# Gate blocks and grouped-product blocks in turns, and the order of long and short matmuls in narrow units

**Profile.** One profiled execution on the slowest core, in us unless ns is written; L12 is line 12 of the kernel. 1 busy time (PEld: TensorE's weight loads), 2 busy tenths in 40 slices (PEclk: granted clock), 3 DMA queues, 4 the chain that ended last, 5 costly groups with the idle time before them and its releaser, 6 DMA issues.

```text
span 2123.6 us, 27451 instructions
## 1 busy us (share of the span) xinstructions
PE 2048.9 (96%) x11048; PEld 1759.0 (83%) x11048; DVE 1438.9 (68%) x1845; ACT 964.8 (45%) x1226; POOL 8.0 (0%) x19
## 2 busy tenths in 40 slices
PE   6987899999999999999999999999999999999998
PEld 6876788888888888888878887787888888888886
DVE  5999874765555555555567665657476888888754
ACT  4433354544434444344445455445444454554542
POOL 0000000000000000000000000000000000000000
PEclk9999999999999999999999999999999999999999
DMA  6554456476565665656645655656656544545573
GB/s 221 170 156 142 149 191 226 146 237 192 188 191 189 188 196 185 192 189 185 194 136 183 189 185 170 210 165 215 193 180 193 162 150 159 169 155 163 166 261 109
DMA packets 305855, 384.20 MB, mean 181 GB/s; under 512 B 11673, under 2 KB 237209, under 8 KB 303936
## 3 DMA queue, kind: packets, MB, share of 16 engines
q1 hardware_dynamic: 305536, 382.22, 56.4%
q10 hardware_dynamic: 192, 0.23, 0.0%
HBM read 378.20 MB, written 4.19 MB: 180 GB/s over the span
## 4 chain that ended last, share of the span: by engine, by line
PE 82%; DVE 12%; issue 2%; ACT 2%; DMA 1%; SPq 0%; POOL 0%; DVEq 0%; POOLq 0%; ACTq 0%
PE job_banks L451 32%; PE job_banks L453 16%; PE job_banks L490 10%; PE job_banks L492 10%; PE job_banks L491 10%; DVE wide_rows L1165 4%; DVE weights_low L1082 4%; PE aux_banks L670 2%; DMA raw_weights<-in_w_in 1%; ACT weights_high L733 1%; DVE value L1098 1%; PE aux_banks L527 1%; DVE wide_rows L1124 0%; ACT wide_rows L756 0%; PE aux_banks L492 0%
## 5 line engine op out<-in xcount | busy, mean ns | idle before, releaser
L1082 DVE TENSOR_TENSOR weights_low<-raw_weights,weights_high 128x1024 fp32r<-128x1024 f32 x696 | 841.6, 1223 | 524.5 <-ACT weights_high L733 522.4
L451 PE MATMUL job_banks<-act_a,weights_high 128*128 128x512 f32 (+1 forms) x3392 | 1156.1, 392 | 29.5 <-DVE value L1098 20.7
L733 ACT ACTIVATE weights_high<-raw_weights 128x1024 fp32r<-128x1024 f32 x696 | 726.4, 1056 | 651.5 <-PE job_banks L453 287.5
L453 PE MATMUL job_banks<-act_a,weights_low 128*128 128x256 f32 (+1 forms) x3344 | 920.3, 276 | 0.0
L451 PEld LDWEIGHTS job_banks<-act_a,weights_high 128*128 128x128 f32 x3392 | 637.1, 189 | 170.6 <-DVE weights_low L1082 30.5
L453 PEld LDWEIGHTS job_banks<-act_a,weights_low 128*128 128x128 f32 x3344 | 634.8, 190 | 0.3
L490 PE MATMUL job_banks<-weights_high,act_b 128*128 128x512 f32 x864 | 338.0, 391 | 0.2 <-DVE act_b L1105 0.2
L492 PE MATMUL job_banks<-weights_high,act_b 128*128 128x512 f32 x864 | 337.0, 390 | 0.0
L491 PE MATMUL job_banks<-weights_low,act_b 128*128 128x512 f32 x864 | 336.8, 390 | 0.0
L492 PEld LDWEIGHTS job_banks<-weights_high,act_b 128*128 128x128 f32 x864 | 162.5, 188 | 34.1
L490 PEld LDWEIGHTS job_banks<-weights_high,act_b 128*128 128x128 f32 x864 | 162.6, 188 | 34.0 <-issue 0.4
(11 more groups left out here) (121 smaller groups left out, 1024.7 us busy)
## 6 DMA issues: line engine op xcount, KB each, us to landing
raw_weights<-in_w_up SPq DMA_DIRECT2D x128, 512.0 KB, 3.7
raw_weights<-in_w_down SPq DMA_DIRECT2D x128, 512.0 KB, 4.3
raw_weights<-in_w_in_b SPq DMA_DIRECT2D x128, 512.0 KB, 4.3
raw_weights<-in_w_in SPq DMA_DIRECT2D x80, 512.0 KB, 3.5
raw_weights<-in_w_in_a SPq DMA_DIRECT2D x64, 512.0 KB, 4.7
raw_weights<-in_w_out SPq DMA_DIRECT2D x32, 512.0 KB, 4.8
raw_weights<-in_w_out_a SPq DMA_DIRECT2D x32, 512.0 KB, 4.5
raw_weights<-in_w_v SPq DMA_DIRECT2D x32, 512.0 KB, 4.5
```

The source lines that it names most:

```text
L451: made = e.matmul(o_both, wh[:, k, cols], rhs, start=opens, stop=False)
L453: made = e.matmul(o[:, 0, low_toks], wl[:, k, cols], x[:, first + kt, 0, low_toks], start=False, stop=kt == job.tiles - 1)
L733: e.activation(high[:, s, :], raw[:, r, :], ACT.Copy).then_inc(*high_done.inc(n))
L1082: e.tensor_tensor(low[:, s, :], raw[:, r, :], high[:, s, :].bitcast(F32), ALU.subtract).then_inc(*low_done.inc(n))
```

**Starting point.**

| what | value |
|---|---|
| median of 3 runs | 2129.32 us (2126.66 to 2129.39) |
| the profiled execution | 2125.41 us, span 2123.6 us |
| TensorE matmuls busy (PE) | 2048.9 us, 96% |
| weight loads busy (PEld) | 1759.0 us, 83% |
| VectorE busy (DVE) | 1438.9 us, 68% |
| ScalarE busy (ACT) | 964.8 us, 45% |
| HBM read | 378.20 MB, 180 GB/s over the span |

**Reference program.**

```python
hdn = rmsnorm(x, norm_a)
u, gate = split(hdn @ w_in_a)                    # w_in_a: 2048 x 4096
pooled = multiscale_causal_pool(u)               # 4 groups of 512 features
y = einsum('bsgc,gcd->bsgd', pooled, w_grp_a).reshape(b, s, 2048) * scale_a
x = x + (y * silu(gate)) @ w_out_a
```

**Patch.** Three things are done. In a narrow unit, for each tile, both long matmuls (one for each feature half) come first and both short ones after them: long, long, short, short instead of long, short, long, short. In the pooling layer the gate jobs and the group jobs take turns: gate 0, gate 1, group 0, gate 2, group 1, and so on to gate 7, group 6, group 7. And the gated product of a group is written over the gate, and split into its two parts once for each whole group, into the places in `act_b` that the group's own pooled input occupied; from there to the end `act_a` and `act_b` change roles. Left out of the diff below are the lines that only change "a" to "b" or back, and those that rename an event.

```diff
@@ -249,6 +249,11 @@
         tiles_g = group_dim // P
         jobs_g = group_dim // NARROW
         grp = [narrow_jobs(w_grp[g], tiles_g, 0, group_dim) for g in range(N_POOL)]
+        group_jobs = [j for g in grp for j in g]
+        gates_and_groups = [("gate", 0, pool_gate[0])]
+        for i in range(1, len(pool_gate)):
+            gates_and_groups += [("gate", i, pool_gate[i]), ("group", i - 1, group_jobs[i - 1])]
+        gates_and_groups.append(("group", len(group_jobs) - 1, group_jobs[-1]))
         proj_a = wide_jobs(w_out_a)
         keys = narrow_jobs(w_k, KT, 0, D)
         vals = wide_jobs(w_v)
@@ -261,7 +266,7 @@
         order = mix_b + mix_a + begun + ended + proj + up[0]
         for s in range(1, SUPERS):
             order += up[s] + down[s - 1]
-        order += down[-1] + pool_u + pool_gate + [j for g in grp for j in g] + proj_a
+        order += down[-1] + pool_u + [j for _, _, j in gates_and_groups] + proj_a
...
@@ -437,10 +442,9 @@
                     kt = u * job.per_unit + k
                     for h in sorted(set(halves) | set(low_halves)):
                         x_there(comes(first + kt, h))
+                    opens = kt == 0 and halves[0] == 0
                     for f in range(2):
                         bank = 2 * job.pair + f
-                        cols = slice(f * P, (f + 1) * P)
-                        opens = kt == 0 and halves[0] == 0
                         if opens and job.before is not None:
                             e.wait_ge(*job.before.freed.at((job.before.id, f)))
                         o = banks[:, bank, :].rearrange("p (a n) -> p a n", a=2)
@@ -448,10 +452,11 @@
                             o_both, rhs = banks[:, bank, :], x[:, first + kt, :, :].rearrange("p a n -> p (a n)")
                         else:
                             o_both, rhs = o[:, :, toks], x[:, first + kt, :, toks]
-                        made = e.matmul(o_both, wh[:, k, cols], rhs, start=opens, stop=False)
-                        if low_halves:
-                            made = e.matmul(o[:, 0, low_toks], wl[:, k, cols], x[:, first + kt, 0, low_toks],
-                                            start=False, stop=kt == job.tiles - 1)
+                        made = e.matmul(o_both, wh[:, k, f * P:(f + 1) * P], rhs, start=opens, stop=False)
+                    for f in range(2 if low_halves else 0):
+                        o = banks[:, 2 * job.pair + f, :].rearrange("p (a n) -> p a n", a=2)
+                        made = e.matmul(o[:, 0, low_toks], wl[:, k, f * P:(f + 1) * P], x[:, first + kt, 0, low_toks],
+                                        start=False, stop=kt == job.tiles - 1)
                 if halves[-1] == 1:
                     made.then_inc(*unit_used.inc(n))
 
@@ -622,31 +627,33 @@
 
             narrow_by_half(pool_u[0:2], "a", by_four("pool"),
                            lambda: run_all(turned("pool", 1, 0, before=("pool", 0))))
-            for job in pool_u[2:] + pool_gate:
+            for job in pool_u[2:]:
                 narrow(job, "a", by_four("pool"))
-            for g in range(N_POOL):
-                for job in grp[g]:
-                    narrow(job, "b", lambda k, h: ("pooled", k // tiles_g), g * tiles_g)
+            for kind, i, job in gates_and_groups:
+                if kind == "gate":
+                    narrow(job, "a", by_four("pool"))
+                else:
+                    narrow(job, "b", lambda k, h: ("pooled", k // tiles_g), i // jobs_g * tiles_g)
 
             def gated_comes(k, h):
-                return ("grp", k // tiles_g, (k % tiles_g) // 2)
+                return "grp", k // tiles_g
 
             for job in proj_a[:-1]:
-                wide(job, "a", gated_comes)
-            wide_by_half(proj_a[-1:], "a", gated_comes, 0, lambda: turned("keys", 0, 2, 1, ("pool", 1)))
+                wide(job, "b", gated_comes)
+            wide_by_half(proj_a[-1:], "b", gated_comes, 0, lambda: turned("keys", 0, 2, 1, ("pool", 1)))
...
-            for i, job in enumerate(pool_gate):
+            for kind, i, job in gates_and_groups:
                 units_of(job)
                 part(job)
+                if kind == "group":
+                    if i % jobs_g == jobs_g - 1:
+                        g = i // jobs_g
+                        e.wait_ge(*product.at(("grp", i)))
+                        split(("grp", g), "b", slice(g * tiles_g, (g + 1) * tiles_g), BOTH,
+                              silu_gate[:, g * tiles_g:(g + 1) * tiles_g, :])
+                    continue
                 dst = silu_gate[:, 2 * i:2 * i + 2, :]
                 e.wait_ge(*gathered.at((job.id, 0)))
                 e.activation(dst, value_of(job), ACT.Tanh, scale=0.5).then_inc(*squashed.inc(("pool_gate", i)))
@@ -945,15 +959,6 @@
                 for j in (2 * i, 2 * i + 1):
                     e.activation(silu_gate[:, j, :], silu_gate[:, j, :], ACT.Copy,
                                  scale=column(ROW_SCALE + j // TILES_A, j % TILES_A)).then_inc(*gate_scaled.inc(j))
-            for g in range(N_POOL):
-                for i, job in enumerate(grp[g]):
-                    units_of(job)
-                    part(job)
-                    k = g * tiles_g + 2 * i
-                    e.wait_ge(*product.at(("grp", g, i)))
-                    if k == 0:
-                        e.wait_ge(*unit_used.at(pool_gate[-1].last))
-                    split(("grp", g, i), "a", slice(k, k + 2), BOTH, value_of(job))
...
@@ -1380,25 +1385,26 @@
                     if i // jobs_g == 0:
                         e.wait_ge(*pads_made.at("pool"))
                     window_means(i // jobs_g, POOL_WINDOWS[i // jobs_g])
-            for i, job in enumerate(pool_gate):
+            for kind, i, job in gates_and_groups:
                 units_of(job)
                 gather(job)
+                if kind == "group":
+                    k = 2 * i
+                    y = silu_gate[:, k:k + 2, :]
+                    e.wait_ge(*gathered.at((job.id, 0)))
+                    e.wait_ge(*gate_scaled.at(k + 1))
+                    e.tensor_tensor(y, value_of(job), y, ALU.mult).then_inc(*product.inc(("grp", i)))
+                    value_free[job.pair] = (product, ("grp", i))
+                    if i % jobs_g == jobs_g - 1:
+                        g = i // jobs_g
+                        split(("grp", g), "b", slice(g * tiles_g, (g + 1) * tiles_g), BOTH,
+                              silu_gate[:, g * tiles_g:(g + 1) * tiles_g, :])
+                    continue
                 dst = silu_gate[:, 2 * i:2 * i + 2, :]
                 e.wait_ge(*squashed.at(("pool_gate", i)))
                 e.scalar_tensor_tensor(dst, dst, 1.0, value_of(job), ALU.add, ALU.mult).then_inc(
                     *product.inc(("pool_gate", i)))
                 value_free[job.pair] = (product, ("pool_gate", i))
-            for g in range(N_POOL):
-                for i, job in enumerate(grp[g]):
-                    units_of(job)
-                    gather(job)
-                    v, k = value_of(job), g * tiles_g + 2 * i
-                    e.wait_ge(*gathered.at((job.id, 0)))
-                    e.wait_ge(*gate_scaled.at(k + 1))
-                    e.tensor_tensor(v, v, silu_gate[:, k:k + 2, :], ALU.mult).then_inc(*product.inc(("grp", g, i)))
-                    e.wait_ge(*product.at(("grp", g, i)))
-                    split(("grp", g, i), "a", slice(k, k + 2), BOTH, v)
-                    value_free[job.pair] = (x_low, ("grp", g, i))
```

More of the change, by code:

```diff
@@ L640, in second_keys @@
                 yield
-            wide_by_half(vals[0:1], "b", by_four("keys"), 0, second_keys)
+            wide_by_half(vals[0:1], "a", by_four("keys"), 0, second_keys)
             aside.finish()
@@ L646, in tensor @@
             for job in vals[1:]:
-                wide(job, "b", by_four("keys"))
+                wide(job, "a", by_four("keys"))
             for job in keys:
-                narrow(job, "b", by_four("keys"))
+                narrow(job, "a", by_four("keys"))
             heads_done = 0
@@ L696, in tensor @@
                 for g, job in enumerate(queries[b]):
-                    narrow(job, "a", by_four("queries"))
+                    narrow(job, "b", by_four("queries"))
                     if g == 0 and b >= 2:
@@ L716, in tensor @@
             for job in proj_b[:-1]:
-                wide(job, "b", gates_come)
-            wide_by_half(proj_b[-1:], "b", gates_come, 0, nothing)
+                wide(job, "a", gates_come)
+            wide_by_half(proj_b[-1:], "a", gates_come, 0, nothing)
         def scalar(e):
@@ L971, in scalar @@
             take_added("x_a", 3, 0)
-            aside.begin(turned("keys", 0, "b", 2, 1, grp[-1][-1].last))
+            aside.begin(turned("keys", 0, "a", 2, 1, pool_gate[-1].last))
             units_of(proj_a[-1])
@@ L975, in scalar @@
             aside.finish()
-            run_all(turned("keys", 1, "b", 0))
+            run_all(turned("keys", 1, "a", 0))
```

(18 more changed lines are left out.)

**Predicted.** From the MLP to the end TensorE was taken as the limit, so distances between matmul starts count. 2129.3 us less 11 for the order and 9 for the turns gave 2109 us; predicted 2110 us, range 2090 to 2122.

**Effect.** Faster: a run takes 0.69% less time than it did.

| kernel | median | ratio to before, with 95% interval |
|---|---|---|
| before | 2128.57 us (2126.66 to 2129.39) | |
| after | 2113.04 us (2111.95 to 2116.50) | 0.9931 (0.9914 to 0.9948) |

The account below looks back on a forecast made before the run.

Parts of the forecast that it names:

- The order: Narrow units behind the mixer: four matmuls take 0.700 us in place of 0.708, over about 344 units, a gain of 11 us.
- Little from the mixer: Mixer: its 80 narrow units wait for VectorE's convolution and gain little from the new order.
- A short matmul behind a short one in another bank: Narrow units: weight load not hidden on bank change, 0.02 us more once in four, 28 us, about 2148 us; slower: chance 0.07.
- The turns: Pooling layer: group jobs' chain fits between gates, removing 1.37 us for each of eight jobs, 11 us, less 2: 9 us.
- 2 us back: Ahead of the projection: the last two groups still stand together, so 2 us of the turns' 11 us are given back.

**Why the prediction of 2110 us was right in its time, and where one of its steps missed.**

The main cause of the measured 15.5 us is the order of the matmuls in narrow units. With the new order alone the kernel took 2116.59 us against 2127.53 us, 10.9 us faster (ratio 0.9948, 0.9933 to 0.9962); with the turns of gate and group jobs alone it took 2124.32 us, 3.2 us faster (ratio 0.9983, 0.9974 to 0.9992).

- **The order, forecast at 11 us: right, measured 10.9 us.** It was reasoned that two long matmuls in a row, and two short ones, cost what they cost where they already followed each other, 0.227 and 0.119 us, which makes 0.700 us for four in place of 0.708. Four took 0.697 us. The single steps came out otherwise: in the MLP a long matmul behind which a long one follows took 0.233 us, not 0.227; a short one behind which a short one follows took 0.115, not 0.119; and the two mixed steps fell as well, from 0.236 and 0.117 us to 0.233 and 0.116 us. The sum of four fell by 0.010 us, more than the 0.008 us of the forecast, but not in all of the 344 units: in the attention stage between 1640 and 1880 us the old order already took 0.701 us for four (mean, without the sets that start right behind small matmuls), so that only 0.004 us was to be had there. The two deviations cancelled; that the sum came out at 11 us is in part luck.
- **Little from the mixer: no gain shows.** There TensorE waits for VectorE: between 20 and 298 us a third of the chain that ended last is VectorE's convolution, in both kernels. At the end of the first output product the two traces are 0.1 us apart, although 80 of the units with the new order lie ahead of it. Other executions with the new order were 0.7 to 2.0 us behind that of before there, so a difference of 0.1 us is smaller than the spread of the executions.
- **A short matmul behind a short one in another bank, which the forecast named as the way to a slower kernel, 0.02 us more for each: it did not happen.** Such a step took 0.115 us. With the two short matmuls of a set swapped, so that as many of them as before stay in the bank of the one ahead, the kernel took 2113.13 us beside 2113.04 us. The bank plays no part.
- **The turns, forecast at 9 us: this is the term that was mis-sized; 3.2 us were measured.** In the kernel before, eight group jobs in a row had a period of 4.20 us, each with 2.83 us of matmuls. The forecast multiplied the excess, 1.37 us, by eight jobs, which gives 11 us, held that the chain of copy, gather and product would fit between gates, and gave only 2 us back. The 11 us were there: from the start of the first group job to the start of the projection the kernel before took 33.57 us for eight units of 2.83 us, 11.0 us more than their matmuls need; 1.6 us of that went to a stretch at half the clock (granted clock 0.50). The 2 us were too few: with the turns alone 6.5 us are lost between the same two starts, and a stretch at half the clock behind them costs another 1.6 us. 11.0 - 6.5 - 1.6 = 2.9 us, near the 3.2 us measured. (With the whole change 7.6 us are lost between the two starts.) Banks alternate between two pairs, so the gate job behind a group job uses the banks of the gate job ahead of it, and only the group job's one unit, 2.8 us, lies between. To free those banks took longer: ScalarE's conversion of a unit eight ahead (1.06 us), then VectorE's conversion of that unit (1.23 us), and only then the gather (0.68 us), about 3.0 us from 1248.4 to 1251.4. So TensorE waited in the kernel after at each such place, seven times, and 2.0 us ahead of the projection. The longest of the seven, 1.5 us, was the first, where VectorE had four conversions in a row, 4.63 us, ahead of the gather. The forecast looked at the group's own chain, which does fit, and not at the gate's.
- **That this is the cause is shown by a run.** With ScalarE's copy and VectorE's gather put ahead of that conversion, and nothing else changed against the kernel after, all these waits were gone and the kernel took 2106.15 us, 6.9 us less than with the change as it stands. Ahead of the projection the tanh and the scaling of the last gate job also stood in front of the copy on ScalarE; what share of the 2.0 us was theirs is not shown.

The Trainium skill, page "TensorE: Matmul & The Clock Gate", section "Architectural detail: the array is 16× 32×32, not 1× 128×128", says that ScalarE and VectorE take their instructions strictly in order. The trace agrees: the gather's input had been ready since 1250.01 us, and it started at 1250.70 us, behind the conversion that stood ahead of it in the program.

The forecast was 20 us in all, 11 for the order and 9 for the turns. The turns gave 5.8 us less than that. That the time still lies only 3 us above 2110 us is in part luck: the first three runs of the kernel before, from which the forecast was counted, had a median of 2129.32 us, and its later thirteen runs one of 2127.53 us. The parts alone add up to 14.1 us, and against these thirteen runs both together gave 14.5 us; the difference is within the spread of the runs.

**What to carry to other kernels.**

Where TensorE looks busy throughout, compare the distances between starts, form by form: 10 ns in a set of four matmuls, made by putting equal lengths next to each other, were worth 0.5% of this kernel. When jobs are reordered to hide a chain, work out anew for each pair of banks how much matmul time lies between its two users, and compare it with all that the freeing engines do first in program order; work for later units that stands ahead of the freeing instruction counts in full. Put the instruction that frees the banks ahead of the work that is needed later.

**What was not expected of the hardware.**

The old order has no single pace: four matmuls took 0.707 us on average in the MLP and 0.701 us in the attention stage, where small matmuls stand between the units (the sets right behind them left out), while the new order took 0.697 us in both. The runs show the pace and its dependence on the order, and that it is not the banks; what within TensorE costs the 10 ns was not tried and stays open.

Ahead of the projection, the kernel after pays more than the wait itself. TensorE had waited 2.0 us for the gather, and for the 3.3 us that follow, the row of the windows view (us, then busy time of PE, PEld, DVE, ACT and POOL, then the granted clock, DMA share and GB/s) gives the granted clock as 0.50, the level of 1.2 GHz:

```profile
1329.70:1333.00 3.30, 3.30 (x9) 2.60 (x8) 2.75 (x4) 0.49 (x1) 0.00 (x0) 0.50 0.92 241
```

Matmuls of 512 columns start 0.43 us apart there (1330.14, 1330.57 and 1331.00 us) instead of 0.227 us, which costs about 1.6 us over eight of them. The kernel before had such a stretch too, within its group jobs (granted clock 0.50 from 1316.7 to 1319.9 us, behind a wait of 2.1 us), so it hardly enters the difference of the two. With copy and gather put ahead of the conversion there was no such wait, and the granted clock stayed at 1.00 from 1116.2 to 1443.6 us.
